# Output projection of a recurrent/MoE block: half of its blocks in three rounded passes, and the first tiles turned later

**Profile.** How to read it: one execution, slowest core, us unless ns; L and a number is a source line. 1 busy time by engine, 2 the same in 40 slices (tenths; PEclk the granted TensorE clock), 3 DMA queues, 4 the chain that set the end, 5 groups by cost and what they waited for, 6 DMA issues and landing times.

```text
span 1166.0 us, 18892 instructions
## 1 busy us (share of the span) xinstructions
PE 1127.2 (97%) x6928; PEld 698.6 (60%) x6928; DVE 735.6 (63%) x1298; ACT 442.9 (38%) x692; POOL 207.1 (18%) x113
## 2 busy tenths in 40 slices
PE   5999999999999999999999999999999999999996
PEld 4879797978888888645643444444444444444443
DVE  8868585858585848585564555555555555555556
ACT  6757565656565656501101122211222212122214
POOL 1433333333342423300010000000000000000000
PEclk9999999999999999999999999999999999999998
DMA  6121212121212121319549999999999999999972
GB/s 237 42 109 42 108 41 108 41 108 44 105 47 101 55 93 42 139 53 402 223 180 406 419 418 420 419 420 421 420 419 420 417 414 417 412 416 415 414 330 81
DMA packets 48295, 286.24 MB, mean 245 GB/s; under 512 B 8994, under 2 KB 10530, under 8 KB 16528
## 3 DMA queue, kind: packets, MB, share of 16 engines
q1 hardware_dynamic: 43088, 272.96, 57.6%
q0 software_dynamic: 5184, 12.98, 2.9%
HBM read 287.62 MB, written 4.19 MB: 250 GB/s over the span
## 4 chain that ended last, share of the span: by engine, by line
PE 52%; DVE 2%; ACT 1%; issue 0%; DVEq 0%
PE pair L1404 21%; PE pair L1467 11%; PE pair L1457 9%; PE pair L901 3%; PE pair L171 2%; PE pair L1066 1%; PE pair L1080 1%; PE pair L1415 1%; PE pair L1059 1%; DVE acc L1612 0%; ACT first L1533 0%; DVE table L1289 0%; PE pair L864 0%; PE pair L1053 0%; DVE left L1290 0%; DVE Sb L851 0%
## 5 line engine op out<-in xcount | busy, mean ns | idle before, releaser
L377 PE MATMUL pair<-hT,w_parts 128*128 128x264 f32 (+1 forms) x2112 | 377.0, 338 | 1.0 <-DVE hT L637 0.5
L377 PEld LDWEIGHTS pair<-hT,w_parts 128*128 128x128 f32 x2112 | 320.8, 189 | 47.1 <-issue 4.0
L224 POOL TENSOR_TENSOR w_parts<-w_raw,w_parts 128x1024 fp32r<-128x1024 f32 x66 | 167.3, 2536 | 310.2 <-ACT w_parts L218 296.8
L1556 DVE TENSOR_TENSOR acc<-acc,pair 128x512 f32<-128x512 f32 x272 | 165.7, 682 | 38.5 <-PE pair L1457 38.5
L1404 PE MATMUL pair<-raw,xgT 128*64 128x512 f32 x768 | 170.1, 595 | 0.0
L893 POOL DMA_INDIRECT xg<-h_rows,idx x36 | 35.8, 993 | 529.4 <-DVE idx L887 461.3
L1404 PEld LDWEIGHTS pair<-raw,xgT 128*64 128x64 f32 x768 | 53.3, 137 | 115.8 <-issue 115.8
L1516 ACT ACTIVATE y_hi<-pair,small 128x512 fp32r<-128x512 f32 x70 | 48.1, 687 | 192.0 <-PE pair L1467 192.0
L1547 DVE TENSOR_TENSOR act_a<-act_s,pair 128x256 f32<-128x256 f32 x35 | 14.8, 422 | 167.6 <-ACT act_s L1509 167.6
L1509 ACT ACTIVATE act_s<-pair 128x256 f32<-128x256 f32 x35 | 13.4, 384 | 224.5 <-PE pair L1404 224.5
L1467 PE MATMUL pair<-raw,aT 128*32 128x512 f32 x768 | 87.4, 595 | 0.0
(11 more groups left out here) (296 smaller groups left out, 1316.8 us busy)
## 6 DMA issues: line engine op xcount, KB each, us to landing
raw<-in_w_gate_up SPq DMA_DIRECT2D x96, 1024.0 KB
raw<-in_w_down SPq DMA_DIRECT2D x48, 1024.0 KB
first<-in_w_gate_up SPq DMA_DIRECT2D x44, 1024.0 KB
w_raw<-in_w_in SPq DMA_DIRECT2D x36, 1024.0 KB, 6.7
first<-in_w_down SPq DMA_DIRECT2D x22, 1024.0 KB
xin<-in_x SPq DMA_DIRECT2D x4, 512.0 KB, 4.8
ws_gu<-in_ws_gate_up SPq DMA_DIRECT2D x1, 2048.0 KB, 9.4
h_rows<-acc SPq DMA_DIRECT2D x4, 512.0 KB, 14.5
```

Source lines behind the costliest of these rows:

```text
L224: pool.tensor_tensor(w[:, n % PARTS, 1], w_raw[:, n // 2, n % 2], w[:, n % PARTS, 0].bitcast(F32), ALU.subtract).then_inc(sem("w_lo_ready" ...
L377: last = pe.matmul(o, w[:, n % PARTS, pw, k * P:(k + 1) * P], hT[ph][:, k, of], start=(k == 0 and m == 0), stop=(k == KB - 1 and m == 2))
L1556: v.tensor_tensor(part, part, SUM[g], ALU.add).then_inc(sem("sum_free"), 1)
```

**Starting point.**

| what | us |
| --- | --- |
| time, median of 3 runs | 1169.12 |
| time, lowest and highest | 1169.02, 1170.75 |
| span of the profiled execution | 1166.0 |
| PE busy | 1127.2 (97%) |
| DVE busy | 735.6 (63%) |
| ACT busy | 442.9 (38%) |
| POOL busy | 207.1 (18%) |
| L171, PE, output projection, as the page sums it | 55.6 (x128) |

**Reference program.**

```python
h = layer_norm(concat(meta_tokens, x))
# per head j of 8: a projection to 8 groups of 128 columns, HGRN2, RG-LRU, gates
merged = sigmoid(gate_hg) * y_hg + sigmoid(gate_lru) * y_lru      # 512 x 1024
mix = merged @ w_out                                              # 1024 x 1024, the output projection
h1 = layer_norm(2**0.25 * h + mix)
scores = sigmoid(h1 @ router_w)                                   # 64 experts, the best 6 of each token
out = layer_norm(2**0.25 * h1 + shared_swiglu(h1) + sum_of_6(w_e * swiglu_e(h1)))
```

**Patch.** The output projection takes its blocks in the order 4, 5, 6, 0, 1, 2, 3, 7. Blocks 4 to 7 stay fp32 matmuls from `merged` and `w_raw`. Blocks 0 to 3 become three fp32r matmuls each, from `w_parts` and from split rows: ACT writes `merged_hi` (four copies of 128x512, in the ring's chunk 0) and POOL writes `merged_lo` (four subtractions of 128x512, over `merged`). In the second block tile 3 is projected straight after tile 2, then tiles 0, 1 and 2 are turned, and the logits of tile 2 are moved behind the turning of tile 3. Since `w_parts` and `merged_hi` are read until the projection ends, the loads of ring chunk 0, of `iota`, `tok_row` and of two chunks of `first` are issued after it.

```diff
--- before.py
+++ after.py
@@ -64,6 +64,8 @@
 ROUNDS_MAX = ROUNDS_MIN + STEPS
 MERGED_CHUNK, NORM_CHUNK = 4, 9
 
+OUT_ORDER = (4, 5, 6, 0, 1, 2, 3, 7)
+
 DOWN_BANK = (4, 2, 6, 4)
 FAR = 4096.0
 
@@ -142,7 +144,12 @@
 
 
         mem["raw"] = sb("raw", [P, RING, CHUNK_W])
-        mem["merged"] = sb("merged", [P, HEADS, T], at=raw_at + MERGED_CHUNK * CHUNK_W * 4)
+        merged_at = raw_at + MERGED_CHUNK * CHUNK_W * 4
+        mem["merged"] = sb("merged", [P, HEADS, T], at=merged_at)
+
+
+        mem["merged_lo"] = sb("merged_lo", [P, PARTS, T], F32R, at=merged_at)
+        mem["merged_hi"] = sb("merged_hi", [P, PARTS, T], F32R, at=raw_at)
         ring_end = top[0]
         mem["slot_of"] = sb("slot_of", [P, ITEMS + BEYOND, TT])
         mem["table"] = sb("table", [P, ITEMS + BEYOND, TT, TAB], BF16)
@@ -168,8 +175,14 @@
 
 def project_out(pe, mem, banks, t, n, j):
 
-    return pe.matmul(banks[2 * (t % 2) + n][:, :], mem["merged"][:, j, t * P:(t + 1) * P],
-                     mem["w_raw"][:, j // 2, j % 2, n * 512:(n + 1) * 512], start=(j == 0), stop=(j == HEADS - 1))
+    to, rows, cols = banks[2 * (t % 2) + n][:, :], slice(t * P, (t + 1) * P), slice(n * 512, (n + 1) * 512)
+    start, stop = j == OUT_ORDER[0], j == OUT_ORDER[-1]
+    if j >= PARTS:
+        return pe.matmul(to, mem["merged"][:, j, rows], mem["w_raw"][:, j // 2, j % 2, cols], start=start, stop=stop)
+    for m, (part, pw) in enumerate((("merged_hi", 0), ("merged_hi", 1), ("merged_lo", 0))):
+        last = pe.matmul(to, mem[part][:, j, rows], mem["w_parts"][:, j, pw, cols], start=(start and m == 0),
+                         stop=(stop and m == 2))
+    return last
 
 
 def front(nc, a, sem, sb, banks, mem, stop, dbg, top, raw_at, ring_end, phase, after_w):
@@ -201,7 +214,7 @@
 
     assert top[0] <= ring_end
     top[0] = after_w
-    w = sb("w_parts", [P, PARTS, 2, D], F32R)
+    w = mem["w_parts"] = sb("w_parts", [P, PARTS, 2, D], F32R)
     reset = sb("reset", [P, TA])
 
     def load_params(sp, j, s):
@@ -461,9 +474,11 @@
 
             for name in ("o_taken", "l_taken", "hg_taken", "lru_taken"):
                 pe.wait_ge(sem(name), HEADS + 1)
-            for j in range(HEADS):
-                if j % 2 == 0:
-                    pe.wait_ge(sem(f"w_here_{j // 2}"), 16 * (HEADS + 1))
+            for m in range(PAIRS):
+                pe.wait_ge(sem(f"w_here_{m}"), 16 * (HEADS + 1))
+            for j in OUT_ORDER:
+                if j < PARTS:
+                    pe.wait_ge(sem("w_lo_ready"), GROUPS * HEADS + PARTS + j + 1)
                 if j == HEADS - 1:
                     pe.wait_ge(sem("merged_done"), HEADS)
                 for t in range(EARLY):
@@ -581,6 +596,12 @@
                     act.activation(pp[:], pp[:], ACT.Sqrt, scale=2.0).then_inc(sem("u_root"), 1)
                     act.wait_ge(pe_sem["rms_done"], j + 1)
                     act.activation(rms[:], B5[:, 0:T], ACT.Sqrt, bias=eps[:], scale=1.0 / P).then_inc(sem("rms_ready"), 1)
+
+
+            act.wait_ge(sem("merged_done"), PARTS)
+            act.wait_ge(sem("u2_ready"), HEADS)
+            for j in range(PARTS):
+                act.activation(mem["merged_hi"][:, j], merged[:, j], ACT.Copy).then_inc(sem("w_hi_ready"), 1)
 
         @block.vector
         def _(v):
@@ -775,6 +796,11 @@
                     split_lo(pool, j, n)
                 for n in range(PARTS):
                     split_lo(pool, j + 1, n)
+
+            for j in range(PARTS):
+                pool.wait_ge(sem("w_hi_ready"), GROUPS * HEADS + PARTS - 1 + j + 1)
+                pool.tensor_tensor(mem["merged_lo"][:, j], merged[:, j], mem["merged_hi"][:, j].bitcast(F32),
+                                   ALU.subtract).then_inc(sem("w_lo_ready"), 1)
     if stop <= 2:
         dump(nc, sem, dbg, merged[:, :, :])
 
@@ -998,12 +1024,11 @@
         sp.dma_start(g1[:], a["norm_rows"][2:3].broadcast_to([P, D])).then_inc(sem("ln1_here"), 16)
         sp.dma_start(b1[:], a["norm_rows"][3:4].broadcast_to([P, D])).then_inc(sem("ln1_here"), 16)
         for t, n in ((rw, "router_w"), (rbias, "router_bias"), (before, "before"), (before2, "before2"),
-                     (count, "count"), (steps6, "steps6"), (e_col, "e_col"), (iota, "iota"),
+                     (count, "count"), (steps6, "steps6"), (e_col, "e_col"),
                      (onehot, "onehot"), (tok, "tok")):
             src = a[n].broadcast_to([P, E]) if n == "router_bias" else a[n]
             sp.dma_start(t[:], src).then_inc(sem("route_here"), 16)
         sp.dma_start(ws_dn[:], a["ws_down"]).then_inc(sem("shared_here"), 16)
-        sp.dma_start(pairs.tok_row[:], a["tok_row"]).then_inc(sem("tok_row_here"), 16)
 
         def bring(third, u, c):
             load_chunk(sp, a, sem, chunk_at(mem, third, u, c), raw_here(third, c), PAIR * third + u, c)
@@ -1011,16 +1036,19 @@
         def ring(slot):
             bring(slot // (CHUNKS * PAIR), slot // CHUNKS % PAIR, slot % CHUNKS)
 
-        for slot in range(NORM_CHUNK):
+        for slot in range(1, NORM_CHUNK):
             if slot not in (MERGED_CHUNK, MERGED_CHUNK + 1):
                 ring(slot)
+
+
+        sp.wait_ge(sem("mix_done"), TT)
+        sp.dma_start(ws_gu[:], a["ws_gate_up"]).then_inc(sem("shared_here"), 16)
+        sp.dma_start(iota[:], a["iota"]).then_inc(sem("iota_here"), 16)
+        sp.dma_start(pairs.tok_row[:], a["tok_row"]).then_inc(sem("iota_here"), 16)
+        for slot in (0, MERGED_CHUNK, MERGED_CHUNK + 1):
+            ring(slot)
         for u in range(PAIR):
             bring(2, u, 1)
-
-        sp.wait_ge(sem("mix_done"), TT)
-        sp.dma_start(ws_gu[:], a["ws_gate_up"]).then_inc(sem("shared_here"), 16)
-        for slot in (MERGED_CHUNK, MERGED_CHUNK + 1):
-            ring(slot)
         for t in range(TT):
             sp.wait_ge(sem("h1_ready"), t + 1)
             sp.dma_start(h1_rows[t * P:(t + 1) * P], acc[:, t]).then_inc(sem("h1_stored"), 16)
@@ -1082,17 +1110,18 @@
             last.then_inc(sem("shared_done"), 1)
 
         project(2)
-        for t in range(EARLY):
+        project(3)
+        for t in range(TT - 1):
             turn(t)
-        project(3)
-        turn(2)
-        pe.wait_ge(sem("route_here"), 16 * 10)
+        pe.wait_ge(sem("route_here"), 16 * 9)
 
         pe.wait_ge(sem("mix_taken"), 3)
-        for t in range(TT - 1):
+        for t in range(TT - 2):
             logits(t)
         turn(TT - 1)
-        logits(TT - 1).then_inc(sem("logits_done"), 1)
+        for t in range(TT - 2, TT):
+            last = logits(t)
+        last.then_inc(sem("logits_done"), 1)
 
         pe.wait_ge(sem("shared_here"), 32)
         pe.wait_ge(sem("mix_taken"), TT)
@@ -1205,7 +1234,7 @@
             mixed(t)
             normed(t)
 
-        v.wait_ge(sem("route_here"), 16 * 10)
+        v.wait_ge(sem("route_here"), 16 * 9)
         v.wait_ge(sem("scores_ready"), 1)
         st(v.tensor_tensor(bs[:], sc[:], each(rbias[:].rearrange("p (a e) -> p a e", a=1)), ALU.add))
         for t in range(TT):
@@ -1279,6 +1308,7 @@
         st(v.tensor_scalar(d1[:], d1[:], -float(HALF), -float(HALF), ALU.mult, ALU.add))
         v.tensor_tensor(base[:, E:ITEMS], d1[:], onehot[:, E:ITEMS], ALU.mult).then_inc(sem("items_ready"), 1)
         v.wait_ge(sem("tables_done"), 1)
+        v.wait_ge(sem("iota_here"), 32)
         st(v.tensor_scalar(slot_of[:, 0:ITEMS].rearrange("p i (b t) -> p b t i", b=2), spread(pair[0]), FAR, None,
                            ALU.subtract))
         for b in range(THIRDS):
@@ -1572,7 +1602,6 @@
 
         v.wait_ge(sem("shared_taken"), TT)
         v.sem_inc(sem("sum_free"), ADDS)
-        v.wait_ge(sem("tok_row_here"), 16)
         pairs.build(v, 0, 3 * PAIR)
         pairs.take_rows(v, 0, 3 * PAIR)
         activate(0, 0)
```

**Predicted.** The prediction took PE to bound the kernel where the change acts. From 1169.1 us it took 4.4 for cheaper products and 1.0 for the order, and added 0.6 for DVE: 1164.3 us, range 1162.5 to 1166.4.

**After the run.** New time over old: 0.9949, so faster.

The changed kernel takes 1164.32 us (median of 12 runs, 1160.33 to 1166.18); the kernel before, timed beside it, 1169.07 us (median of 12, 1165.68 to 1175.16). Run against run the ratio is 0.9949 with a 95% interval of 0.9933 to 0.9966, which is 6.0 us less (4.0 to 7.8). The difference of the medians is 4.75 us.

What follows compares the result with a forecast made beforehand.

Steps and rivals of the forecast that it cites:

- PE bounds this part: Output projection: both stretches run on PE without a gap, and the chain of waits goes through them and the router's work.
- A product costs 0.866 us in fp32 and 0.728 us in three passes: Projection blocks 0 to 3: 0.138 us less for each of 8 products per tile, 4.4 us for four tiles.
- POOL's subtractions hold up DVE by 2.5 to 4 us: First two tiles' projection: DVE's chain, ending some 4.5 us before PE, may come 2.5 to 4 us later.
- the block's end comes 0.6 us late: End of that block: it may end on DVE, taking 0 to 1.6 us off the gain, 0.6 likely.
- The new order hides an ACT copy of 1.03 us behind the last projection: Turns and logits: tile 2's logits cover the copy, turning tiles 0 to 2 fills DVE's 6 us; 1.0 us less.
- The loads that are issued later are never waited for: Loads behind the projection: all should land before the tables are done, so the expert loop shifts whole.
- The rival that these loads hold PE up: Late loads, 7 MB, delay h1 stores and shared weights; loop starts 4 us later and more: 1171.6 us; no separate chance.

**Why the prediction was right, and where its terms were off.**

The measured outcome is 6.0 us less (4.0 to 7.8), and its main cause is the cheaper products: four of the eight blocks of the output projection, as three rounded matmuls each in place of one fp32 product, take TensorE less time. The stretch of the first two tiles (from the first product to DVE's first addition of the residual) shrinks from 28.04 to 25.45 us and that of the last two from 27.74 to 25.12, together 5.2 of the 6.2 us that the changed part of the trace loses. With all products put back to fp32, and the new order of turns and logits and the late loads kept, these stretches were 28.03 and 27.73 us again and the ratio to the kernel before was 1.0002 (0.9982 to 1.0022).

The forecast was 1164.3 us, 4.8 us less, in a range of 1162.5 to 1166.4, with 0.91 for faster. The measured median is 1164.32, beside 1169.07 for the kernel before. By the ratio the gain is larger than forecast by about 1 us, and the trace says the same, so the close hit in the median owes something to chance. Step by step:

- **PE bounds this part, and what PE saves, the kernel saves.** Right. No wait of PE appeared in the projections. From the first expert product to the end it was 552.29 us before and 552.47 after: the expert loop moved as a whole.
- **A product costs 0.866 us in fp32 and 0.728 us in three passes, so 0.138 us is saved 32 times: 4.4 us.** The mechanism was right, the term too small: 5.2 us were measured, 2.62 / 16 = 0.164 us for each. The fault is in how 0.243 us for one rounded matmul was read. It is the length of a run of 24 (5.82 us) divided by 24, and that length holds the tail of the last matmul, which the next work overlaps. The next PE work began 5.66 us after the run's start in the kernel before (489.41 - 483.75), and 5.65 after the change: 0.235 us each. With 0.235 the three cost 0.706 us and 0.160 is saved. The fp32 figure suffered less, since its run had 64 records for one such tail. Inside the changed projection, where no tail stands, twelve rounded matmuls take 2.78 us (0.695 for three) and eight records of fp32 3.43 us (0.858 for a product): 0.163 us less, as good as what was measured. The Trainium skill, in FP8 and Floating Point Precision, TensorE Precision Notes, says that a true fp32 product takes four passes of the array. An estimate by that count alone, three passes instead of four, would save 0.217 of 0.867 us; the trace doesn't bear it out in full, it shows 0.164, for a rounded matmul costs 0.232 us here, a little more than a quarter of the fp32 product.
- **POOL's subtractions hold up DVE by 2.5 to 4 us, and the block's end comes 0.6 us late (0 to 1.6).** The cause was right, the size too high. DVE came 1.8 us late (two products of 1.58 and 1.63 us instead of 0.69) and still ended 0.25 us ahead of PE, so the term is zero. The prediction took its price from a DVE product of 2.88 us beside a POOL subtraction of 1024 columns, 2.94 us long, which is 2.2 us lost. The rows' subtractions have 512 columns, 6.79 us for four, and each of the products beside them lost 0.9 us. Only two of DVE's products with both operands in SBUF fell into these 6.79 us; a reciprocal of 3.35 us, which doesn't suffer, filled the rest. How thin the room was is shown by doubling POOL's subtractions: DVE then ended the block, and the next one began 2.06 us later. Which of the two suffers isn't fixed: in the changed kernel's trace the product that had lost 2.2 us before began in the same moment as POOL's subtraction of 1024 columns, at 484.68, and took 0.68 us, while POOL took 2.94 us for it instead of the 2.35 of the next one. These rows fit the reading that the one that begins second waits for the other's running operation; no run isolates that. The Trainium skill, in SBUF — State Buffer, Who interferes with whom, states that a DVE instruction with two inputs in SBUF contends with a GpSimd instruction that reads SBUF, and one with at most one such input does not, outside the modes that use both port pairs. With that rule the traces here agree: 1.6 against 0.69 us for the first kind, 3.35 and 3.35 for the reciprocal.
- **The new order hides an ACT copy of 1.03 us behind the last projection: 1.0 us.** Right in mechanism, and nearly in size: 0.98 us by the trace, over the turns of the four tiles and the router's products. With only tile 2's logits put back ahead of tile 3's turn, the copy stood bare again and the stretch grew from 11.18 to 12.57 us, more than the 12.16 before the change. So the hidden copy is worth 1.4 us, and turning three tiles in a row, which the prediction took for free, costs 0.4 of it. The order by itself was too small to be timed.
- **The loads that are issued later are never waited for.** Right. With those loads late and no cheaper products, the stretch from the first shared product to the first expert product took 53.84 us, against 53.96 before. The rival that these loads hold PE up was put at 1171.6 us, which is 7.3 us above the forecast, though it names only 4 us and "more"; nothing of it appeared.

The sum of the terms as measured is 2.6 + 2.6 + 1.0 = 6.2 us, where the forecast had 4.4 + 1.0 - 0.6 = 4.8. The two misses, 0.8 us on the products and 0.6 on DVE, have the same sign.

**What to carry to other kernels.**

Read the cost of one matmul from the start of a run to the start of the next work on PE, not from the length of the run: over 24 matmuls the tail was worth 3%, and the difference of two such costs was off by a sixth (0.138 against 0.164 us). When work is put on POOL beside DVE, count only DVE's operations with two operands in SBUF that will overlap it, price each by a POOL operation of the same length (2.2 us lost beside one of 2.9 us, 0.9 beside those of 1.7), and compare the delay with how far DVE ends ahead of what closes the block. A copy between two dependent steps on PE can be hidden by independent PE work at least as long, here one tile's logits.

**What the runs showed that was not expected.**

TensorE's granted clock falls to half for some us now and then, and most of the spread between executions of one kernel goes with it. Stretches of the changed kernel, with busy time of PE, PEld, DVE, ACT and POOL (instructions), granted clock, DMA share and GB/s:

```profile
566.00:568.00 2.00, 2.00 (x10) 1.48 (x10) 1.76 (x8) 0.00 (x0) 0.00 (x0) 0.65 1.02 418
568.00:570.00 2.00, 2.00 (x4) 0.84 (x3) 1.83 (x7) 0.00 (x0) 0.00 (x0) 0.50 1.04 428
570.00:572.00 2.00, 2.00 (x6) 0.83 (x5) 0.79 (x6) 0.00 (x0) 0.00 (x0) 0.99 1.03 434
```

The clock, 1.00 in the 2 us before, goes to 0.50 of full, the 1.2 GHz level, and back within some 3.5 us, and the shared products under it take 8.55 instead of 6.97 us: 1.6 us for one fall. PE is never idle in these rows; what it did before the fall were the routing's matmuls of 64 columns and of one. In the kernel before, the fall at 415 us came within half a us of the end of 64 matmuls of 16 columns, and so did the one at 475 us in the changed kernel; the one at 44 us came behind an idle stretch of PE of 1.97 us; with tile 2's logits put back ahead of tile 3's turn, one came after the logits' 16 matmuls of 64 columns (8.62 instead of 6.92 us for the first shared product). The same work passes many times at full clock, and where a fall comes differs between executions. With all products in fp32 one fall lasted some 6.6 us, from about 302 to 308 us. No fall lay between 640 and 1150 us, in the expert loop, in any of the five traces.

Over the 25 later runs of the kernel before, the mean granted clock goes from 0.987 (1176.40 us, the slowest) to 0.997 (1165.61 us, the fastest), and a straight line through them gives 1.09 us for each 0.001. The fall shown above gives nearly the same, an estimate: 3.4 us at half clock in 1163.5 us take 0.0015 off the mean and cost 1.6 us. Runs at the same clock: at 0.994 five runs of the kernel before average 1167.99 us and five of the changed kernel 1161.80, 6.2 us apart; at 0.991 it is one run of 1170.27 against five that average 1165.15, 5.1 apart. These sets were not timed together, so they only say that clock falls don't make the gain. What decides in which execution the clock falls stays open.
